# Another buffer for the level 1 mask of a blocked triangular inverse

## The chip, the cores and the metric

The kernel runs on one core of one Trainium2 chip. The metric is the device time of one execution in microseconds; of several executions the median counts. Engines are named as the profile names them: PE is TensorE, DVE VectorE, ACT ScalarE, POOL GpSimd, SP SyncE, whose queue issues nearly all transfers.

## The reference, cut to what matters

The reference is one step of a hybrid trunk: two layers, for 128 context tokens (stream s = 0) and 128 latent tokens (s = 1). Every layer normalises, projects, runs four head groups side by side (gated DeltaNet, retention, attention, short convolution), projects back, and then runs a mixture of 32 experts. The part that matters here is the gated DeltaNet, which runs forwards and backwards, and whose update needs the inverse of a triangular matrix for each head:

```python
low = jnp.where(strict, jnp.einsum('nbhcd,nbhed->nbhce', kb, k) * decay, 0.0)
eye = jnp.eye(CHUNK, dtype=jnp.float32)
t_inv = lax.linalg.triangular_solve(eye + low, jnp.broadcast_to(eye, low.shape), left_side=True, lower=True)
u = t_inv @ (v * bt[..., None])
w = t_inv @ (kb * jnp.exp(gc)[..., None])
```

The kernel treats all 128 tokens of a stream as one triangle, so each direction has four 128 x 128 matrices to invert, one for a head.

## The kernel before, in words

The whole program is written out by hand, one instruction stream for each engine, with semaphores between them; nothing is scheduled by a tool. Each engine executes its stream in order. In each of the two layers the mixer's DeltaNet part is passed twice, for s = 0 and s = 1, so the inverse runs four times.

**The inverse.** It merges blocks of doubled size in `LEVELS` = 7 levels b = 0 to 6. A direction is called a group, g = 0 (forwards) or 1 (backwards). A group has eight buffers of 128 x 512 floats in `arena` (four heads of 128 x 128), named `group(g, part)`: part 2 holds the matrix to invert, parts 3 and 4 the inverse so far and its transpose, part 6 the mask product, part 5 the product of a level, part 1 the attention weights. A level does this:

- GpSimd (L1804) multiplies part 2 by the level's constant mask of 0 and -1 and writes part 6; it counts `inv_c`.
- TensorE (L750 through the helper's line L687, or L752 at levels 0 and 6) multiplies part 6 with part 3 into PSUM, and counts `inv_dmm`. This is called the level's product below. It waits for `inv_c` and for VectorE's last update of part 3.
- ScalarE (L1212) copies the product from PSUM to part 5, from level 1 on.
- TensorE (L783 at level 1, L687 at the levels behind it) multiplies parts 4 and 5 in both orders.
- VectorE (L1565, L1567) adds the results to parts 3 and 4.

Level 0 is simpler: its product is the masked matrix transposed, and VectorE makes part 3 from PSUM plus the identity (L1559) and part 4 from part 6 plus the identity (L1560). L1560 is the one place where VectorE reads the mask product.

**What orders the masks.** Part 6 is one buffer, so a mask waits for the readers of the one before it. At level 0 GpSimd waits for VectorE's L1527, which makes part 2. At level 1 it waits for L1560 of the same group (semaphore `inv_upd`, L1800), since L1560 reads part 6. At later levels it waits for the product of the level before (`inv_dmm`, L1803). Behind the masks of levels 2 and 3 GpSimd's queue has one more multiplication each (L1808), for the attention weights.

**What else is in TensorE's queue.** Around the first levels it has work of another kind. Behind level 0 a third of a piece of the conditioning projection (16 small products, L486, shown as x32); in the s = 1 pass two filler products (L512) in front of that. Behind the product of level 1 a small transposition (L495), in the s = 0 pass 4 more products of L486, and then L783. In the s = 0 pass 4 products of L486 also stand on both sides of the product at levels 2 to 5. ScalarE copies the conditioning row out of PSUM (L1065) in front of level 1's copies, and VectorE adds it to the parameters (L1286).

**Behind the inverse** TensorE computes the new values, the outputs and states (L795, L808, L814); then comes the output projection (L833), the second normalisation, the routing, and the experts (L898, L912). The ring of four slots that holds the projection's weights also takes the experts' weights, so SP issues the first expert transfers as pieces of the projection are done.

Of the kernel before, what the change touches and what calls it, by code (L numbers as in the profile page):

```python
# [25 lines left out]
ALU = mybir.AluOpType  # L26
AX = mybir.AxisListType

P = 128
# [4 lines left out]
HEADS, HD = 4, 64  # L34
# [147 lines left out]
def build_trunk(nc, src, dst):  # L182
    with ExitStack() as ctx:
# [65 lines left out]
        def C(name):  # L249
            return const[:, CONST[name]]  # L250
# [7 lines left out]
        def bc(ap, *shape):  # L258

            return ap.broadcast_to([P, *shape])  # L260
# [15 lines left out]
        levels = C("levels").rearrange("p (d b c) -> p d b c", d=2, b=LEVELS)  # L276
# [3 lines left out]
        def group(g, part):  # L280
            at = g0 + g * GROUP_W + part * 512
            return arena[:, at:at + 512].rearrange("p (h c) -> p h c", h=HEADS)

        tail = g0 + 2 * GROUP_W
        z = arena[:, tail:tail + 512].rearrange("p (g n) -> p g n", g=2)
# [176 lines left out]
        def _(pe):  # L462
# [9 lines left out]
            for l in range(DEPTH):  # L472
# [84 lines left out]
                for s in range(NS):  # L557
                    for cut in range(2):
                        for k in range(KT):
                            last = tok_mm(s, cut, k, h_lo, tok_hi, stop=k == KT - 1)  # L560
# [4 lines left out]
                for v in range(12):  # L565
                    u = v + TOK_UNITS
                    if u in free_of:
                        name, n = free_of[u]
# [4 lines left out]
                    for m in range(2):  # L573
                        out, tile = ps[:, proj_bank(u), m * TOK:(m + 1) * TOK], slice(m * P, (m + 1) * P)
                        for k in range(KT):
# [3 lines left out]
                            last = mm(out, low[:, k, tile], ph_hi[:, k, :], start=False, stop=k == KT - 1)  # L579
# [5 lines left out]
                for b in range(4):  # L585
                    last = mm(bank(b), C("blockones"), norm[:, b * 512:(b + 1) * 512], start=True, stop=True)
# [17 lines left out]
                for s in range(NS):  # L604
                    for j in range(2):
                        last = mm(ps[:, s, j * 256:(j + 1) * 256], natqk[:, j, s * P:(s + 1) * P],
                                  npad[:, j, s].rearrange("p i c -> p (i c)"), start=True, stop=True)
                for j in range(2):
                    last = mm(ps[:, 2, j * 256:(j + 1) * 256], natqk[:, j, P:TOK],
                              Q("ck")[:, j * 256:(j + 1) * 256], start=True, stop=True)  # L610
# [5 lines left out]
                for s in range(NS):  # L616
                    for j in range(2):
                        last = mm(ps[:, 6 + s, j * 256:(j + 1) * 256], retqk[:, 2 + j, s * P:(s + 1) * P],
                                  rpad[:, j, s].rearrange("p i c -> p (i c)"), start=True, stop=True)
# [3 lines left out]
                for j in range(2):  # L623
                    last = nc.tensor.transpose(ps[:, 5, j * P:(j + 1) * P], retqk[:, 2 + j, 0:P], ident)
# [7 lines left out]
                for b in range(3):  # L632
                    for h in range(HEADS):
                        last = nc.tensor.transpose(ps[:, b, h * P:(h + 1) * P],
                                                   nat_s[:, (b * HEADS + h) * P:(b * HEADS + h + 1) * P], ident)
# [6 lines left out]
                for j in range(2):  # L642
                    for s in range(NS):
# [5 lines left out]
                        for n, (v, p) in enumerate(parts):  # L649
                            last = mm(ps[:, 3, j * 256 + s * P:j * 256 + (s + 1) * P], v, p,  # L650
                                      start=n == 0, stop=n == len(parts) - 1)
# [31 lines left out]
                def half_blocks(out, h, left, right):  # L683

                    for c in range(2):
                        part = slice(HD * c, HD * (c + 1))
                        last = mm(ps[part, out, h * P + HD * c:h * P + HD * (c + 1)], left[:, h, part], right[:, h, part],  # L687
                                  start=True, stop=True, tile_position=(0, HD * c), skip_group_check=True)
                    return last

                for s in range(NS):
# [48 lines left out]
                    for b in range(LEVELS):  # L740
                        for g in range(2):
                            n = (s * LEVELS + b) * 2 + g + 1
                            pe.wait_ge(sem["inv_c"], rise(l, "inv_c", n))
                            if b > 0:
                                pe.wait_ge(sem["inv_upd"], rise(l, "inv_upd", inverse_count(s, b - 1, g, 0, 0)))
                            elif g == 0:
                                pe.wait_ge(sem["gr_dec"], rise(l, "gr_dec", 2 * s + 2))
                            for h in range(HEADS):
                                if 0 < b < LEVELS - 1:
                                    last = half_blocks(2 + g, h, group(g, 6), group(g, 3))  # L750
                                else:
                                    last = mm(ps[:, 2 + g, h * P:(h + 1) * P], group(g, 6)[:, h, :],  # L752
                                              group(g, 3)[:, h, :] if b else ident, start=True, stop=True)
                            last.then_inc(sem["inv_dmm"], 1)

                        i, first, count = ada_piece(s, b)
                        if b == 0:
                            if s == 1:
                                keep_busy(7, 2, slice(P, 512))
                            ada(l, i, 6 + s, range(first, first + count))  # L760
                            continue
                        if b == 1:
                            if s == 0:
                                pe.wait_ge(sem["vt_act"], rise(l, "vt_act", 1))
                            else:
                                pe.wait_ge(sem["z_dve"], rise(l, "z_dve", 1))
                            pe.wait_ge(sem["kd_dve"], rise(l, "kd_dve", 1))
                            ada_transpose(l, ADA_FIRST + 2 + 2 * s, 7 - s)
                        now = count if b == LEVELS - 1 else count // 2
                        if now:  # L770
                            ada(l, i, 6, range(first, first + now))
                        for g in range(2):
                            m = (s * (LEVELS - 1) + b - 1) * 2 + g + 1
                            pe.wait_ge(sem["inv_dev"], rise(l, "inv_dev", m))
                            pe.wait_ge(sem["inv_upd"], rise(l, "inv_upd", inverse_count(s, b - 1, g, 1, 0)))
                            for out, left, right in ((4 + g, group(g, 4), group(g, 5)), (g, group(g, 5), group(g, 4))):
                                if out >= 4 and b == LEVELS - 1:
                                    continue
                                for h in range(HEADS):
                                    if 1 < b < LEVELS - 1:  # L780
                                        last = half_blocks(out, h, left, right)
                                    else:
                                        last = mm(ps[:, out, h * P:(h + 1) * P], left[:, h, :], right[:, h, :], start=True, stop=True)  # L783
                                last.then_inc(sem["inv_umm"], 1)
                        if now < count:
                            ada(l, i, 6, range(first + now, first + count))
                        elif count:
                            pe.wait_ge(sem["ada_dve"], ADA_TURN[l, i - 1])
                            ada_transpose(l, i, 7)
# [944 lines left out]
        def _(pool):  # L1734
            G = nc.gpsimd
# [3 lines left out]
            for l in range(DEPTH):  # L1739
# [49 lines left out]
                for s in range(NS):  # L1789
                    for b in range(LEVELS):  # L1790
                        for g in range(2):
                            n = (s * LEVELS + b) * 2 + g + 1

                            if b == 0:
                                pool.wait_ge(const_rest, 16)
                                pool.wait_ge(const_in, 32)
                                pool.wait_ge(sem["gr_dec"], rise(l, "gr_dec", 2 * s + g + 1))
                            if b == 1:
                                pool.wait_ge(const_in, 32)
                                pool.wait_ge(sem["inv_upd"], rise(l, "inv_upd", inverse_count(s, 0, g, 1, 0)))  # L1800
                            elif n > 2:
                                pool.wait_ge(const_in, 32)
                                pool.wait_ge(sem["inv_dmm"], rise(l, "inv_dmm", n - 2))  # L1803
                            G.tensor_tensor(group(g, 6), group(g, 2), bc(levels[:, g, b, :].unsqueeze(1), HEADS, P), ALU.mult)\  # L1804
                             .then_inc(sem["inv_c"], 1)
                        if b in (2, 3):

                            G.tensor_tensor(group(b - 2, 1), group(b - 2, 1), bc(upto[b - 2].unsqueeze(1), HEADS, P), ALU.mult)\  # L1808
                             .then_inc(sem["gr_attn"], 1)
                    if s == 0:  # L1810
                        pool.wait_ge(const_in, 32)
                        pool.wait_ge(sem["gs_st"], rise(l, "gs_st", 1))
                        pool.dma_start(dst["s_gdn"][l],
                                       state[:].rearrange("p d j n -> p (d j n)")).then_inc(state_out, 16)
# [163 lines left out]
```

## Time and profile before

| | |
|---|---|
| median of three runs | 1064.94 us (1064.58 to 1068.01) |
| the profiled execution's own time | 1066.11 us |
| its span, first to last instruction | 1064.3 us |
| mean granted clock of PE, of full speed | 0.942 |
| PE busy | 886.5 us (83%) |
| DVE busy | 350.9 us (33%) |
| ACT busy | 220.8 us (21%) |
| POOL busy | 106.0 us (10%) |
| line L1804, the masks | 56 instructions, 59.9 us |

A busy share is a mean over stages with different limits, so it says little here: the stage of the inverse is some 30 us long, four times, and is read from its own timeline. Matmuls are pipelined and their ends are modelled. In the trace an fp32 product is two MATMUL instructions, so the 8 products of a 128 x 128 level for both groups show as x16. A timeline row merges neighbouring instructions of one line and engine; the text in brackets at its end is the engine's idle time in front of it and what ended that.

### The profile page before, as it was taken

The numbers are of one execution on the slowest core, as the hardware profiler recorded it, in microseconds if no ns is written. First come the engines' busy times: TensorE is split into PE (matmuls) and PEld (weight loads), VectorE is DVE, ScalarE is ACT, GpSimd is POOL, SyncE is SP. The second block draws the span as 40 slices with busy tenths as digits, with TensorE's granted clock in tenths as the row PEclk, the third lists the DMA queues.
The fourth block names the chain that finished last, engine by engine and source line by source line (L and its number), as shares of the span: only waits on it lengthen the run. The fifth ranks groups of instructions, "written<-read, shape, count | busy, mean of one in ns | idle before, by whom it ended". The sixth has DMA issues, their size and how long they took to land.

```text
span 1064.3 us, 20633 instructions
## 1 busy us (share of the span) xinstructions
PE 886.5 (83%) x9384; PEld 680.6 (64%) x9384; DVE 350.9 (33%) x683; ACT 220.8 (21%) x392; POOL 106.0 (10%) x109
## 2 busy tenths in 40 slices
PE   4799988989999766766789999999899987667775
PEld 4699866878776434434449995687877644434442
DVE  0546555455142000000046746655512400000002
ACT  2434441212121000000034445121202200000000
POOL 0000112423001000000010003151500100000000
PEclk9799999999989988888989999999999998888989
DMA  9984583120387999999996546000409499999996
GB/s 385 424 347 164 231 356 152 74 76 9 117 357 289 422 420 420 421 421 420 420 429 269 195 161 248 6 2 6 160 22 424 187 421 422 421 421 420 422 421 255
DMA packets 33242, 299.08 MB, mean 281 GB/s; under 512 B 1792, under 2 KB 2048, under 8 KB 4992
## 3 DMA queue, kind: packets, MB, share of 16 engines
q1 hardware_dynamic: 32736, 296.67, 67.8%
q8 instruction: 76, 1.25, 0.5%
q0 software_dynamic: 416, 1.05, 0.3%
q14 instruction: 14, 0.11, 0.0%
HBM read 295.61 MB, written 2.10 MB: 280 GB/s over the span
## 4 chain that ended last, share of the span: by engine, by line
PE 54%; DMA 34%; DVE 6%; ACT 3%; issue 2%; POOL 0%; SPq 0%; DVEq 0%; POOLq 0%; ACTq 0%
DMA ring_all<-in_moe 32%; PE ps L898 8%; PE ps L833 5%; PE ps L579 4%; PE ps L577 4%; PE ps L578 4%; PE ps L687 4%; PE ps L486 3%; DMA ring<-in_ada_w 3%; PE ps L536 2%; PE ps L783 2%; PE ps L512 2%; PE ps L876 1%; PE ps L752 1%; PE ps L912 1%
## 5 line engine op out<-in xcount | busy, mean ns | idle before, releaser
L898 PE MATMUL ps<-ring_all,arena 128*32 128x256 f32 x2048 | 150.8, 460 | 98.1 <-DMA ring_all<-in_moe 96.8
L898 PEld LDWEIGHTS ps<-ring_all,arena 128*32 128x32 f32 x2048 | 81.8, 131 | 165.4 <-DMA ring_all<-in_moe 81.0
L579 PE MATMUL ps<-arena_r,ring_r 128*128 128x256 f32 x384 | 108.7, 283 | 0.0
L577 PE MATMUL ps<-arena_r 128*128 128x256 f32 x384 | 107.9, 281 | 0.0
L578 PE MATMUL ps<-hT_r,arena_r 128*128 128x256 f32 x384 | 106.6, 278 | 0.0
L1700 DVE TENSOR_TENSOR arena<-ps,arena 128x256 f32<-128x256 f32 x16 | 6.8, 424 | 296.0 <-ACT arena L1252 296.0
L486 PE MATMUL ps<-ring,condp 128*32 128x128 f32 x1536 | 56.0, 297 | 21.1 <-DMA ring<-in_ada_w 17.0
L1325 DVE TENSOR_TENSOR ring_r<-ring,arena_r 128x2048 fp32r<-128x2048 f32 x24 | 54.8, 2291 | 54.2 <-ACT arena_r L1094 54.0
L578 PEld LDWEIGHTS ps<-hT_r,arena_r 128*128 128x128 f32 x384 | 72.1, 188 | 0.0
L577 PEld LDWEIGHTS ps<-arena_r 128*128 128x128 f32 x384 | 72.1, 188 | 0.0
L579 PEld LDWEIGHTS ps<-arena_r,ring_r 128*128 128x128 f32 x384 | 71.8, 187 | 0.0
L1252 ACT ACTIVATE arena<-ps 128x256 f32<-128x256 f32 x16 | 6.1, 383 | 302.9 <-PE ps L898 302.9
L912 PE MATMUL ps<-ring_all,arena 128*32 128x512 f32 x512 | 58.7, 595 | 10.6 <-DVE arena L1704 7.8
L1804 POOL TENSOR_TENSOR arena<-arena,const 128x512 f32<-128x512 f32 x56 | 59.9, 1089 | 64.9 <-PE ps L687 26.6
L876 PEld LDWEIGHTS ps<-arena 128*128 128x128 f32 x512 | 58.4, 192 | 7.8 <-issue 7.8
L687 PE MATMUL ps<-arena 128*64 128x64 f32 x1664 | 56.4, 224 | 8.1 <-POOL arena L1804 4.8
L486 PEld LDWEIGHTS ps<-ring,condp 128*32 128x32 f32 x1536 | 45.4, 119 | 27.4 <-issue 20.7
L876 PE MATMUL ps<-arena 128*128 128x128 f32 x512 | 61.4, 278 | 0.4 <-issue 0.3
L512 PE MATMUL ps<-const 128*128 128x512 f32 (+1 forms) x132 | 61.5, 598 | 0.0
L687 PEld LDWEIGHTS ps<-arena 128*64 128x64 f32 x1664 | 51.6, 138 | 14.2 <-POOL arena L1804 5.9
L926 PEld LDWEIGHTS ps<-arena 128*128 128x128 f32 x256 | 47.3, 190 | 19.2 <-ACT arena L1258 13.4
L926 PE MATMUL ps<-arena 128*128 128x256 f32 x256 | 59.5, 386 | 0.0
(281 smaller groups left out, 1119.5 us busy)
## 6 DMA issues: line engine op xcount, KB each, us to landing
ring_all<-in_moe SPq DMA_DIRECT2D x46, 4096.0 KB, 24.4
ring<-in_ada_w SPq DMA_DIRECT2D x16, 3072.0 KB, 11.0
ring<-in_w_feat SPq DMA_DIRECT2D x8, 3072.0 KB, 20.1
ring_all<-in_moe SPq DMA_DIRECT2D x4, 2048.0 KB, 22.8
ring<-in_w_tok SPq DMA_DIRECT2D x2, 2112.0 KB, 26.3
ring<-in_w_out SPq DMA_DIRECT2D x2, 2048.0 KB, 8.5
ring<-in_w_out SPq DMA_DIRECT2D x4, 1024.0 KB, 8.4
param<-in_param SPq DMA_DIRECT2D x2, 1280.0 KB, 17.2
```

What stands on the lines that cost most here:

```text
L486: last = mm(ps[j:j + 32, bank_in, column:column + P], condp[:, k, lead:lead + 32], slot[:, k * 768 + m * P:k * 768 + (m + 1) * P], start=u ...
L512: mm(ps[:, bank_out, cols], ident, const[:, cols], start=cols.start == 0, stop=True, skip_group_check=True)
L577: mm(out, hi, ph_hi[:, k, :], start=k == 0, stop=False)
L578: mm(out, hi, h_lo[:, k, :], start=False, stop=False)
L579: last = mm(out, low[:, k, tile], ph_hi[:, k, :], start=False, stop=k == KT - 1)
L687: last = mm(ps[part, out, h * P + HD * c:h * P + HD * (c + 1)], left[:, h, part], right[:, h, part], start=True, stop=True, tile_position= ...
L876: last = mm(ps[:, 5 + half, k * P:(k + 1) * P], ht[:, s, at:at + P], sel_cols[:, s, q * P:(q + 1) * P], start=s == 0, stop=s == 1)
L898: last = mm(ps[rows, 4, w * FF:(w + 1) * FF], xg[:, q % 2, k, rows], gate_rows(w, e, k), start=k == 0, stop=k == KT - 1, tile_position=(0, ...
L912: last = mm(ps[rows, 5 + half, :], act_t[:, kk * P + CAP * e:kk * P + CAP * (e + 1)], down_rows(kk, e, half), start=kk == 0, stop=kk == 1, ...
L926: last = mm(ps[:, f // 2, (f % 2) * TOK:(f % 2 + 1) * TOK], ysb[:, f * P:(f + 1) * P], sel_t[:, q % 2, :], start=q == 0 and f % 2 == 0, st ...
L1325: tt(tiles768(ring_r[slot][:], cols), tiles768(ring[slot][:], cols), pw_hi[v % 2], ALU.subtract).then_inc(sem["p_lo"], 1)
L1804: G.tensor_tensor(group(g, 6), group(g, 2), bc(levels[:, g, b, :].unsqueeze(1), HEADS, P), ALU.mult)\
```

## The change

Level 1's mask product goes to part 5 instead of part 6. Part 5 is the buffer into which ScalarE copies the product of level 1 once that product has been computed from the mask. TensorE reads the level 1 mask from there. On GpSimd the wait of level 1 falls away: its masks follow those of level 0 in its queue without a wait. Level 2's mask, the next one written to part 6, now waits for L1560 in place of level 1's product; levels 3 to 6 wait as before.

```diff
+        def merge_mask(g, b):
+
+            return group(g, 5 if b == 1 else 6)
...
                                 if 0 < b < LEVELS - 1:
-                                    last = half_blocks(2 + g, h, group(g, 6), group(g, 3))
+                                    last = half_blocks(2 + g, h, merge_mask(g, b), group(g, 3))
...
-                            if b == 1:
+                            if b == 2:
                                 pool.wait_ge(const_in, 32)
                                 pool.wait_ge(sem["inv_upd"], rise(l, "inv_upd", inverse_count(s, 0, g, 1, 0)))
-                            elif n > 2:
+                            elif n > 2 and b != 1:
                                 pool.wait_ge(const_in, 32)
                                 pool.wait_ge(sem["inv_dmm"], rise(l, "inv_dmm", n - 2))
-                            G.tensor_tensor(group(g, 6), group(g, 2), bc(levels[:, g, b, :].unsqueeze(1), HEADS, P), ALU.mult)\
+                            G.tensor_tensor(merge_mask(g, b), group(g, 2), bc(levels[:, g, b, :].unsqueeze(1), HEADS, P), ALU.mult)\
                              .then_inc(sem["inv_c"], 1)
```

## Rows read from the trace of the kernel before

**Rows 1.** The chain that ended last: start us, us, what

```profile
149.55 2.79 issue
...
174.15 1.89 PE ps L704 x16
...
193.88 1.08 PE ps L687 x32
...
333.15 20.11 DMA ring_all<-in_moe
...
730.34 3.49 PE ps L704 x16
...
758.11 1.25 issue
```

**Rows 2.** L1804: GpSimd idle until L1560; TensorE idle until L1804 (us, times)

```profile
  DVE arena L1560: 17.7, 8
...
  PE ps L687: 4.8, 6
```

**Rows 3.** Timeline, layer 0, s=0: start us, us, instruction, [idle before]

```profile
179.09 2.14 POOL L1804 TENSOR_TENSOR arena<-arena,const 128x512 f32<-128x512 f32 x2 [4.18 <-DVE arena L1527]
...
183.10 0.68 DVE L1560 TENSOR_TENSOR arena<-arena,const 128x512 f32<-128x512 f32 x1
...
183.28 1.08 PE L486 MATMUL ps<-ring,condp 128*32 128x128 f32 x32
183.70 0.68 DVE L1559 TENSOR_TENSOR arena<-ps,const 128x512 f32<-128x512 f32 x1
183.93 1.09 POOL L1804 TENSOR_TENSOR arena<-arena,const 128x512 f32<-128x512 f32 x1 [2.69 <-DVE arena L1560]
184.31 1.26 DVE L1560 TENSOR_TENSOR arena<-arena,const 128x512 f32<-128x512 f32 x1
...
185.08 0.69 PE L687 MATMUL ps<-arena 128*64 128x64 f32 x16 [0.71 <-POOL arena L1804]
185.71 3.18 POOL L1804 TENSOR_TENSOR arena<-arena,const 128x512 f32<-128x512 f32 x3 [0.69 <-DVE arena L1560]
...
186.86 0.69 PE L687 MATMUL ps<-arena 128*64 128x64 f32 x16 [1.09 <-POOL arena L1804]
...
187.47 0.48 PE L495 MATMUL ps<-const,adarow 128*128 128x12 f32 x2
...
188.47 5.06 PE L783 MATMUL ps<-arena 128*128 128x128 f32 x32
```

**Rows 4.** Timeline, layer 0, s=1

```profile
234.79 1.08 PE L486 MATMUL ps<-ring,condp 128*32 128x128 f32 x32
...
235.80 0.69 PE L687 MATMUL ps<-arena 128*64 128x64 f32 x16
...
236.53 0.60 ACT L1212 ACTIVATE arena<-ps 128x512 f32<-128x512 f32 x1 [0.32 <-PE ps L687]
...
237.07 0.69 PE L687 MATMUL ps<-arena 128*64 128x64 f32 x16 [0.58 <-POOL arena L1804]
...
237.68 0.39 PE L495 MATMUL ps<-const,adarow 128*128 128x12 f32 x2
...
237.93 3.82 PE L783 MATMUL ps<-arena 128*128 128x128 f32 x32
```

**Rows 5.** Timeline, layer 1, s=0

```profile
693.12 1.08 PE L486 MATMUL ps<-ring,condp 128*32 128x128 f32 x32
...
697.31 0.39 PE L495 MATMUL ps<-const,adarow 128*128 128x12 f32 x2
...
697.99 3.84 PE L783 MATMUL ps<-arena 128*128 128x128 f32 x32
```

**Rows 6.** Windows: stretch, us, busy by engine, PEclk, DMA, GB/s

```profile
188.00:191.00 3.00, 3.00 (x20) 2.62 (x21) 0.51 (x2) 0.18 (x1) 1.94 (x2) 0.50 0.95 404
698.00:702.00 4.00, 4.00 (x44) 3.79 (x40) 2.20 (x4) 0.02 (x1) 1.78 (x2) 1.00 0.00 0
```

## The prediction, made blind

> **What bounds the kernel now.** I read the chain that ended last first, because a wait is worth only what it adds to that chain. From the convolution of the first layer to the output projection the chain is almost unbroken TensorE work, and behind the projection it turns into the expert weights' transfers, the first of them at 333.15 [rows 1]. The reader should see that both halves hang together: the expert transfers write over the slots that the projection reads, so they are issued as its pieces are consumed, and whatever the mixer saves in front of the projection moves the whole of what follows. No transfer sets the pace inside the inverse.
>
> Next I read who waits for the mask line, L1804. GpSimd stands 17.7 us, 8 times, behind VectorE's L1560, and TensorE stands 4.8 us, 6 times, behind the mask [rows 2]. Eight is two groups in four passes (two layers, two streams s), so this is level 1 alone; later levels' masks keep TensorE waiting nowhere.
>
> Then I read the timeline of one pass, layer 0, s = 0 [rows 3]. GpSimd makes level 0's two masks from 179.09 to 181.23 and has nothing to do until 183.93. There it makes level 1's mask of group 0, once L1560 has copied level 0's mask out of the same buffer. L1560 of group 1 takes 1.26 us instead of 0.68, and only behind it (185.57) comes the mask of group 1, at 185.71. TensorE's first level 1 product waits 0.71 us and its second 1.09 us. The chain passes through just these, L1560 and then L1804. The s = 1 pass has more TensorE work in front and only the second product waits, 0.58 us [rows 4]. Layer 1 repeats both patterns [rows 5], which makes the six waits.
>
> **The change, part by part.** What is removed is a wait: level 1's masks no longer stand behind L1560. No instruction is added or taken away, no DMA moves, and the queue of SP is not touched. On GpSimd's own queue the two level 1 masks move ahead of the wait on L1560; that wait now stands in front of level 2's masks, and behind it are queued level 2's masks and the multiplication of L1808.
>
> *Masks.* The two of level 0 take 2.14 us together, so four run from 179.09 to about 183.33; level 1's are ready at 182.3 and 183.3, before TensorE can want them.
>
> *TensorE in s = 0.* The level 1 product can start when its queue gets there. The block of L486 (x32) begins at 183.28; in the pass where no wait follows, such a block occupies 234.79 to 235.80, 1.01 us [rows 4]. So the product starts at 184.29. Its other operand, VectorE's L1559 of group 1, ends at 184.38, ahead of group 1's half. Both groups without a wait take 1.08 us (level 2's row at 193.88 [rows 1]), so L495, next in the queue, comes at 185.37 and not at 187.47: **2.10 us**. In layer 1: 693.12 + 1.01 + 1.08 = 695.21 against 697.31 [rows 5], again **2.10 us**.
>
> *TensorE in s = 1.* The first product stays at 235.80; both end after 1.08 us, so L495 comes at 236.88 instead of 237.68, and L783 0.25 us later, at 237.13. ScalarE's copy of group 0, which L783 needs, ends at the same 237.13 (236.53 + 0.60). L783 started at 237.93: **0.80 us** [rows 4]. Layer 1's s = 1 pass has the same rows once more, with the same gaps: **0.80 us**.
>
> *Clock.* In layer 0, s = 0, the granted clock falls to 0.50, which is 1.2 GHz instead of 2.4, from 188 to 191, right behind the thin stretch in which TensorE waits for the masks. L495 to L783 takes 1.00 us there and 0.68 in layer 1, where the clock stays at 1.00; L783 takes 5.06 against 3.84 [rows 3, 5, 6]. With the thin stretch gone I take the fall to be gone too: 0.32 + 1.22 = **1.54 us**. Bounds: zero, if it stays, and 1.54. I take the upper end, since the row of layer 1 that shows the same instructions without a fall is the nearest. Against it speaks that layer 1 had the same thin stretch without a fall, so the cause is not settled by it.
>
> *Level 2's masks,* the wait's new place: L1560 of group 0 still ends near 183.9, group 1's near 185.7, so the masks end near 186.9 and L1808 near 188.0. The level 2 product, at 193.88 before, would be at about 190.2: 3 us of cover. If that cover were gone, the old wait would be back one level later. Level 3's masks wait for level 2's product, as before.
>
> *VectorE and GpSimd side by side.* L1560 of group 1, with both operands in the state buffer, runs 1.26 us under a mask; L1560 of group 0, with no mask running, 0.68; L1559, one operand in PSUM, keeps 0.68 under a mask [rows 3]. In the changed order the last level 1 mask still runs when L1560 of group 0 begins, 183.10 to 183.33. Counting by the rows, L1560 ended 0.55 us behind the mask that covered it (183.93 + 1.09 = 185.02, and 185.57), so here it ends at 183.88, 0.1 us late, and L1559 of group 1 at about 184.5. Group 1's product wants it at 184.29 + 0.54 = 184.83. I take zero; the bound is a whole mask, 1.09 us, below as a rival.
> The Trainium skill, SBUF — State Buffer, in SBUF: two separate sides, says that such a VectorE operation and a GpSimd operation take the shared ports as a lock for the whole instruction, and the other one blocks. This speaks against the change, as it puts a mask where none ran; by that rule alone the sum would be that of the lock rival below. The trace agrees, by 1.26 against 0.68.
>
> **Sum:** 2 x 2.10 + 2 x 0.80 + 1.54 = 7.34 us, against the profiled execution's own 1066.11 (span 1064.3 and 1.8 around it): 1058.8. The median of the three runs is 1.17 us lower. If ordinary executions lack that fall of the clock, the sum against the median is 1064.94 - 5.80 = 1059.1, so the two agree within 0.4.
>
> **The rivals.**
> *The clock moves.* All quiet stretches of TensorE come 2 to 7 us earlier, and falls of the clock may go or appear behind them. Price from L704: 3.49 us in layer 1 behind one, 1.89 in layer 0 without, so 1.60 [rows 1]. One fewer gives 1057.2; two more give 1062.0. For it: one of two equal thin stretches had a fall. Against: the runs shown lie within 3.4 us. Chance 0.15, of which 0.10 for the slower side.
> *The lock costs a mask.* L1560 of group 0 loses a whole 1.09 us; L1559 of group 1 then ends at 185.47 instead of 184.38, and group 1's product starts 0.64 us after 184.83, in both s = 0 passes: 1.3 us less gain, 1060.1. In s = 1 TensorE comes later (236.34) than even the delayed L1559. For it: the 1.26. Against: only 0.23 us of overlap by the rows. Chance 0.10.
> *Nothing arrives.* The change doesn't do what it says, since another wait of the level 1 product or of L783 is met at the same time as the mask was, or the transfers at the end swallow it: 1064.9. For it: several waits meet there. Against: L1559, L1560 and the copy all have their ends in the rows, and the expert transfers' issue follows TensorE. Chance 0.06.
> *Slower, by TensorE's code.* Twice in the chain TensorE stands for over 1 us while nothing that the profile shows holds it: 2.79 us at 149.55 and 1.25 us at 758.11 [rows 1], the second beside a full weight transfer. A TensorE that runs ahead of its instruction supply meets such a gap. One of 2.79 in each of the four passes costs 11.2 and ends at 1069.9, slower; it decides only with all four, as three (8.4) give 1067.1. Against: three of the four passes show none of that size. Chance 0.04.
>
> **How the numbers follow.** The forecast has 0.65, with a range of its own of 1057.2 to 1060.5 (its clock term at zero against the profiled time gives 1060.3). I count 0.3%, 3.2 us, as what a measurement can tell from no change. Faster: 0.65 + 0.10 + 0.12 of the clock's 0.15 = 0.87. Same: 0.06 + 0.03 = 0.09. Slower: 0.04. The range ends low at 1056.0, which is 1057.2 less the 1.17 by which the median lies below the profiled time, and high at 1062.0, the clock's two more falls; about 0.06 lies under it and 0.12 over it.
>
> **What would show it.** Right: the four masks of L1804 in one stretch of some 4.2 us; no TensorE wait for L1804 at all, against 4.8 us; L495 1.0 to 1.2 us behind the start of the level 1 product in s = 0; L783 at 3.8 us in all four passes with a granted clock of 1.00; L1560 of group 0 at 0.7 to 0.9 us; GpSimd's first wait on L1560 in front of level 2. Later levels keep their 3.8 and 3.3 us of period, and the projection starts some 6 to 7 us earlier in all. Wrong: a wait of TensorE for L1559, L1560 or the mask at level 2; a mean mask above 1.1 us; falls of the clock behind 215 or 725 that were not there; larger gaps named "issue"; or a mixer that ends earlier and expert transfers that do not.

## The result, and the profile after

The changed kernel takes 1055.71 us as a median of six runs (1052.3 to 1059.86); the kernel before, run beside it, 1066.52 (1064.58 to 1069.93). The ratio is 0.9892, with a 95% interval of 0.9867 to 0.9917: about 11 us faster, where 7.3 were forecast. The median lies 0.3 us under the low end of the predicted range (1056.0 to 1062.0); later runs of the same kernel, with a median of 1056.64 and a single one of 1056.8, lie inside it. The profiled execution took 1056.14 us, with a span of 1054.2.

In the changed kernel the lines behind 283 have moved by four: the mask is L1808, the half-block product L691, L1564 and L1563 are VectorE's two updates of level 0, L787 the two products of level 1, L490 and L499 the conditioning work, L708 and L714 the first products of a pass, L1546 and L1556 two more VectorE lines (L1542 and L1552 before). The timeline of layer 0, s = 0, which answers to [rows 3]:

```profile
179.28 4.24 POOL L1808 TENSOR_TENSOR arena<-arena,const 128x512 f32<-128x512 f32 x4 [5.81 <-DVE arena L1531]
...
183.29 0.77 DVE L1564 TENSOR_TENSOR arena<-arena,const 128x512 f32<-128x512 f32 x1
...
183.46 1.08 PE L490 MATMUL ps<-ring,condp 128*32 128x128 f32 x32
...
184.21 1.10 POOL L1808 TENSOR_TENSOR arena<-arena,const 128x512 f32<-128x512 f32 x1 [0.69 <-DVE arena L1564]
...
184.47 1.15 PE L691 MATMUL ps<-arena 128*64 128x64 f32 x32
...
185.56 0.39 PE L499 MATMUL ps<-const,adarow 128*128 128x12 f32 x2
...
186.23 3.84 PE L787 MATMUL ps<-arena 128*128 128x128 f32 x32
```

Four masks stand in one stretch of 4.24 us. Both groups of the level 1 product follow the L490 block without a gap, and L499 comes 2.10 us behind the start of that block, where it took 4.19 [rows 3]. GpSimd's next wait on L1564 now stands in front of level 2's masks, the first of them the row at 184.21. The view of line L1808, which answers to [rows 2], has under "who waited for it" nothing at all:

```profile
  DVE arena L1564: 9.0, 8
...
who waited for it (us, times):
```

The s = 1 pass of layer 0 answers to [rows 4]:

```profile
226.74 0.86 DVE L1546 TENSOR_TENSOR arena<-arena 128x256 f32<-128x256 f32 x1
...
227.53 1.57 DVE L1556 TENSOR_TENSOR arena<-arena 128x512 f32<-128x512 f32 x1
...
229.25 0.69 DVE L1563 TENSOR_TENSOR arena<-ps,const 128x512 f32<-128x512 f32 x1 [0.15 <-PE ps L756]
...
231.33 1.08 PE L490 MATMUL ps<-ring,condp 128*32 128x128 f32 x32
...
232.34 1.15 PE L691 MATMUL ps<-arena 128*64 128x64 f32 x32
...
233.42 0.39 PE L499 MATMUL ps<-const,adarow 128*128 128x12 f32 x2
```

L499 follows the start of L490 by 2.09 us and not 2.89: 0.80 gained. The reader should also look at the three VectorE rows. In the kernel before, the first two of them are these, in the same pass; the section on the hardware comes back to them:

```profile
230.20 0.42 DVE L1542 TENSOR_TENSOR arena<-arena 128x256 f32<-128x256 f32 x1
...
230.55 0.68 DVE L1552 TENSOR_TENSOR arena<-arena 128x512 f32<-128x512 f32 x1
```

**Where the time went.** In the mixers the stretches of TensorE's queue between two of its rows have the same length in both profiles to 0.02 us, but for a few, so the whole difference of the two profiled executions, 1066.11 - 1056.14 = 9.97 us, can be laid out:

| where | us |
|---|---|
| L490 (L486) to L499 (L495), four passes: 2.09 + 0.80 + 2.10 + 0.80 | 5.79 |
| L787 comes 0.05 to 0.06 us later behind L499 in s = 1, and takes 0.01 to 0.02 longer | -0.14 |
| falls of the clock: 5.25 us in the mixers and routings before, 3.18 after | 2.07 |
| the gap named "issue" in layer 1, s = 1, levels 2 to 6 | 0.47 |
| before the first projection (a first weight transfer and the clock there) | 1.43 |
| the rest, experts included | 0.35 |

The chain that ended last, of the changed kernel, shows two of the rows that make up the third line. To be compared with [rows 1]: the fall at L704 in layer 1 (3.49 us at 730.34) is gone, and one stands at the first pass of layer 0, where there was none (1.89 at 174.15). This last one, and the 1.43 us of the table's fifth row, lie ahead of the edited masks (179.28); the two profiles of the kernel before differ there too, so they are not the change's doing.

```profile
172.70 3.42 PE ps L708 x16
...
723.71 1.89 PE ps L708 x16
...
749.12 0.98 issue
```

### The profile page after: what moved, and what is told of

Its sections match the earlier page's. It is cut to its first block, busy times and chain, and to the rows that moved or that the text cites. A ratio compares the mean times of both kernels' runs of the same rounds, so it can differ in the third digit from the quotient of the medians.

```text
span 1054.2 us, 20625 instructions
## 1 busy us (share of the span) xinstructions
PE 881.3 (84%) x9384; PEld 675.6 (64%) x9384; DVE 353.5 (34%) x683; ACT 220.2 (21%) x392; POOL 106.8 (10%) x109
## 4 chain that ended last, share of the span: by engine, by line
PE 55%; DMA 34%; DVE 5%; ACT 3%; issue 2%; SPq 0%; DVEq 0%; POOL 0%; ACTq 0%; POOLq 0%
DMA ring_all<-in_moe 32%; PE ps L902 8%; PE ps L837 5%; PE ps L583 4%; PE ps L581 4%; PE ps L582 4%; PE ps L691 4%; PE ps L490 3%; DMA ring<-in_ada_w 3%; PE ps L540 2%; PE ps L787 2%; PE ps L516 2%; PE ps L756 1%; PE ps L880 1%; PE ps L812 1%
## 5 line engine op out<-in xcount | busy, mean ns | idle before, releaser
L490 PE MATMUL ps<-ring,condp 128*32 128x128 f32 x1536 | 53.2, 287 | 21.9 <-DMA ring<-in_ada_w 17.8
L1808 POOL TENSOR_TENSOR arena<-arena,const 128x512 f32<-128x512 f32 x56 | 60.6, 1103 | 56.6 <-PE ps L691 27.2
L490 PEld LDWEIGHTS ps<-ring,condp 128*32 128x32 f32 x1536 | 42.9, 115 | 28.3 <-issue 21.0
L837 PE MATMUL ps<-hT,ring 128*128 128x256 f32 x256 | 56.1, 380 | 2.3 <-DVE hT L1595 2.3
L691 PE MATMUL ps<-arena 128*64 128x64 f32 x1664 | 55.3, 224 | 3.0 <-DVE arena L1569 1.4
```

Source lines behind the costliest of these rows:

```text
L490: last = mm(ps[j:j + 32, bank_in, column:column + P], condp[:, k, lead:lead + 32], slot[:, k * 768 + m * P:k * 768 + (m + 1) * P], start=u ...
L837: last = mm(ps[:, f // 2, (f % 2) * TOK:(f % 2 + 1) * TOK], slot[:, at:at + P], hT[:, k, :], start=k == 0, stop=k == KT - 1)
L1808: G.tensor_tensor(merge_mask(g, b), group(g, 2), bc(levels[:, g, b, :].unsqueeze(1), HEADS, P), ALU.mult)\
```

## The experiments

**The same comparison again.** No edit.

> The changed kernel once more, unaltered, beside more runs of the kernel before. Theory A (the four waits are worth 5.8 us in every execution, and the clock falls behind the thin stretches cost on average another 1 to 3 us, so that the true gain is 7 to 9): 7 to 9 us under before. Theory B (the gain is 5.8 to 7.3 and the 11 us of the first comparison were scatter): 5.5 to 7.3. Theory C (something beyond the inverse got faster in every execution, the first stage or the expert transfers): 10 to 12.

Measured: 1056.64 us as a median, ratio 0.9910 (0.9887 to 0.9933), which is 9.6 us (7.1 to 12.0). So the excess over the waits was no scatter of the first comparison: theory B's 5.5 to 7.3 is nearly excluded. The interval holds theory A's 7 to 9 and theory C's 10 to 12, so this run does not choose between them; what the profiles say of C stands under "The sum" below.

**Halves.** The change in one stream only; the edit for s = 0, against the changed kernel (the other half is its mirror image):

```diff
-            return group(g, 5 if b == 1 else 6)
+            return group(g, 5 if b == 1 and s == 0 else 6)
...
-                            if b == 2:
+                            if b == (2 if s == 0 else 1):
...
-                            elif n > 2 and b != 1:
+                            elif n > 2 and not (b == 1 and s == 0):
```

> The change in the two s = 0 passes alone; s = 1 masks as before. Waits alone: 2 x 2.10 = 4.2 us under before. Theory A: 5.5 to 7.5, since both thin stretches that can pull the clock down lie in s = 0. Theory B: 4.2 to 5.7. Theory C: 4.2 plus whatever the other stage gives, up to 9. TensorE waits for the mask twice only, 1.2 us in all.

> The change in the two s = 1 passes alone. All theories on the waits: 2 x 0.80 = 1.6 us under before; theory A and B 1.0 to 2.2; theory C up to 5. VectorE's L1546 and L1556 of the changed kernel run under the masks here as there (0.4 to 1.1 and up to 1.6 us), and if that lateness reached TensorE, the gain would be under 1 us.

Measured: s = 0 alone 0.9921 (0.9900 to 0.9942), 8.4 us (6.2 to 10.7); s = 1 alone 0.9986 (0.9968 to 1.0005), 1.5 us with an interval from 0.5 us slower to 3.4 faster. TensorE's waits for the mask fall from 4.8 us to 1.2 and to 3.6, as each half should leave them. The s = 1 half agrees with its waits of 1.6. The s = 0 half has 4 us more than its waits of 4.2, and its interval excludes the waits alone. The excess belongs to s = 0, as far as these intervals go.

The profile of the s = 1 half, whose s = 0 passes are those of before, shows how dear a fall behind the thin stretch can be. In layer 1 its level 1 products, L787 behind the waits, take 6.41 us instead of 3.84. This is their row in its timeline:

```profile
698.81 6.41 PE L787 MATMUL ps<-arena 128*128 128x128 f32 x32
```

And this is that stretch in its windows (columns as in [rows 6]), with the granted clock at 0.50, 1.2 GHz, throughout:

```profile
698.00:704.00 6.00, 6.00 (x34) 5.58 (x34) 1.55 (x3) 0.39 (x1) 2.06 (x2) 0.50 0.01 3
```

**Filling the thin stretch.** The kernel before, with products whose result nobody reads in TensorE's waits; the waits stay.

```diff
                             n = (s * LEVELS + b) * 2 + g + 1
+                            if b == 1 and s == 0:
+                                keep_busy(4, 1, slice(P, 3 * P) if g == 0 else slice(0, 512))
+                            elif b == 1 and g == 1:
+                                keep_busy(4, 1, slice(P, 3 * P))
                             pe.wait_ge(sem["inv_c"], rise(l, "inv_c", n))
```

> The kernel before, all its waits kept, with filler products of TensorE (into a free PSUM bank) inside the level 1 waits: about 0.5 and 0.9 us in s = 0, 0.5 us in s = 1. The stretch is no longer thin, so only the clock can change. So far the changed kernel lies 10.3 us under before as a mean of all runs, the s = 0 half alone 8.6, the s = 1 half 1.3, against waits of 5.8, 4.2 and 1.6. Theory A (the excess of 4.4 in s = 0 is the clock, which falls behind the thin stretch, 2.2 us a pass on average): 3.5 to 5 us under before, with L783 at 3.8 us and a granted clock of 1.00 behind level 1 in all passes. Theory B (scatter): within 1 us of before. Theory D (the excess is not the clock but something that comes earlier with the waits gone, such as the layer's transfers): within 1 us of before.

Measured: 0.9997 (0.9980 to 1.0014), no difference. L783's counterpart takes 3.82 to 3.84 us in all four passes, as theory A wants, but the time does not fall as it asks: its 3.5 to 5 us are excluded, so the excess as a whole is not the clock behind the thin stretch. The interval reaches 2.1 us under before, so a gain of 1.54 us, the prediction's term, is not excluded by this run. What its profile has is a fall elsewhere, at the start of layer 1's s = 1 pass, where the kernel before has one too. In its chain this is the row of L704 in layer 1, s = 1 (it answers to 3.49 in [rows 1]):

```profile
731.29 3.36 PE ps L704 x16
```

**The wait without the gain.** The changed buffer, and GpSimd's old wait in front of level 1:

```diff
-                            if b == 2:
+                            if b in (1, 2):
                                 pool.wait_ge(const_in, 32)
                                 pool.wait_ge(sem["inv_upd"], rise(l, "inv_upd", inverse_count(s, 0, g, 1, 0)))
```

> The changed buffer with the old wait: level 1's mask goes to part 5, but GpSimd still waits for L1560 of its group in front of it. If the wait is the cause, TensorE waits some 4.8 us, 6 times, for the mask again and the time is before's within 1.5 us. If the buffer by itself mattered (another place in the memory), it would stay near the changed kernel's, 8 to 10 us under before. Theory A also expects a fall of the clock in one or both of the s = 0 passes of its profile, between 3 and 7 us long, with 1.5 to 3 us of cost each.

Measured: 1.0006 (0.9990 to 1.0022). The view of the mask's line has the waits of [rows 2] again, 17.8 against 17.7 us for GpSimd and the same 4.8 for TensorE:

```profile
  DVE arena L1564: 17.8, 8
...
  PE ps L691: 4.8, 6
```

So the gain hangs on the wait; by the place of the buffer the time moves by less than 2.4 us either way, and nothing can be told from zero. Its s = 0 passes show no fall behind level 1; the falls that it has in the mixers lie at the starts of both s = 1 passes, with a short one at layer 1's routing.

**Filling other waits of the changed kernel.** One filler more in front of every pass, one in front of L812, one more in front of the projection:

```diff
-                keep_busy(7, 2)
+                keep_busy(7, 3)
                 pe.wait_ge(sem["ret_out"], rise(l, "ret_out", 1))
...
                     if s == 1:
+                        keep_busy(0, 1)
...
+                    keep_busy(0, 1, slice(0, 2 * P))
                     pe.wait_ge(sem["vn_dve"], rise(l, "vn_dve", 2 * s + 2))
...
-                keep_busy(0, 2)
+                keep_busy(0, 3)
```

> The changed kernel, with filler products in other waits of TensorE in the same part: one more in front of each pass (1.04 to 1.09 us of idle time there), one in front of L808's counterpart (0.58), one more in front of the projection (1.1). Theory A: falls of the clock at the start of the passes, which cost 1.5 to 1.6 us each where they occur, get rarer; 1 to 4 us under the changed kernel. Theory B and D: no difference, or slower by up to 1 us where a filler outlasts its wait.

Measured: 1055.62 us, ratio to before 0.9897 (0.9874 to 0.9921), beside 1055.71 and 1056.64 of the changed kernel. No difference can be told. Its one profile has no fall at the start of any pass, but keeps the one at the routing of layer 0. A version that is clearly better than the changed kernel did not come out of this.

**Late, but busy.** By now the profiles suggested another reading, theory E: what counts is how late the later quiet stretches come. Two kernels test it against theory F, that the excess belongs to the waits. One takes the changed kernel and gives the s = 0 passes their lateness back as filler, with TensorE busy; the other takes the kernel before and makes it later still, by 1.3 us.

```diff
                             last.then_inc(sem["inv_dmm"], 1)
+                        if b == 1 and s == 0:
+                            keep_busy(4, 2)
+                            keep_busy(4, 1, slice(0, P))
```

> The changed kernel, with about 2.1 us of filler products of TensorE behind the level 1 product in the two s = 0 passes. It has none of the waits, TensorE is busy all through, and everything behind comes as late as in the kernel before. Theory E (the excess of 4.4 us over the waits comes from where the later quiet stretches fall, the start of the last s = 1 pass and the routing: shifted by 2 us they escape the clock's fall): the falls at the start of the second layer's s = 1 pass (1.4 to 1.6 us) and at its routing (0.4 to 1.5 us) come back, and the time is 1 to 4 us under before. Theory F (the excess belongs to the waits themselves, however they act): the filler costs its 4.2 us and no more, 5.5 to 7 us under before.

```diff
                             last.then_inc(sem["inv_dmm"], 1)
+                        if b == 1 and s == 0:
+                            keep_busy(4, 1)
+                            keep_busy(4, 1, slice(0, 192))
```

> The kernel before with all its waits, and about 1.3 us of filler products behind the level 1 product in the two s = 0 passes: more work and no wait less. Plain sum (theory F): 2.6 us slower than before. Theory E: the later quiet stretches move by 1.3 us against the clock's falls, the falls at the start of the second layer's s = 1 pass and at its routing go, and the time is between 2 us faster and 1 us slower than before, in spite of the added work.

Measured: the first 0.9983 (0.9968 to 0.9998), 1.8 us under before (0.2 to 3.4), so theory F's 5.5 to 7 is excluded and theory E's 1 to 4 holds. The filler put L783's counterpart 1.94 us later in each pass, 3.9 in all, but the median rose by 7 to 8 us over the changed kernel's. In its profile the fall at the start of layer 1's s = 1 pass is back, beside others. Its chain, the rows of L708 in layer 1, s = 0 and s = 1:

```profile
681.06 3.49 PE ps L708 x16
...
728.88 3.52 PE ps L708 x16
```

And the second of them in its windows, at a granted clock of 0.50 with TensorE busy all the time:

```profile
729.00:732.00 3.00, 3.00 (x16) 3.00 (x16) 1.12 (x4) 0.20 (x3) 0.00 (x0) 0.50 0.16 49
```

The second: 1.0003 (0.9991 to 1.0015). Its filler puts L783's counterpart 1.19 us later in each pass, 2.4 in all, and the time rises by 0.3 us (-1.0 to 1.6). Theory F's 2.6 lies outside; theory E's -2 to 1 holds. But its one profile doesn't show where the other 2 us went: the routing's fall of layer 1 is down to 0.09 us, the one at the start of the s = 1 pass is still there, and one behind level 1 has come, 5.0 us of falls in all, no fewer than in the other profiles with all of before's waits. The time speaks for E, the place that E named does not.

**Two more profiles.**

> The kernel before, unaltered, for one more profile. Theory E: a fall of the clock at the start of the second layer's s = 1 pass and a shorter one at its routing again. Behind the level 1 wait of s = 0 a fall in some executions only.

> The changed kernel, unaltered, for one more profile. Theory E: no fall of the clock at the start of the second layer's s = 1 pass and none at its routing.

Measured in single runs: 1062.96 us for the kernel before and 1056.8 for the changed one. The first contradicts its expectation. It has no fall at the start of layer 1's s = 1 pass and none at its routing, and it is the faster of the two profiled executions of that kernel. In its chain the row of L704 in layer 1, s = 1, to be put beside 3.49 in [rows 1], is:

```profile
729.26 1.89 PE ps L704 x16
```

The second behaves as expected. All profiles can be put side by side. Most falls cost 1.5 to 1.7 us, those at layer 1's routing often less, and one 3.1. The numbers are the excess of a stretch of TensorE's rows over its shortest in any profile:

| profile | at the start of layer 0, s = 0, ahead of the edit | later in layer 0 | at the start of layer 1, s = 0 | behind its level 1 | at the start of layer 1, s = 1 | at its routing | sum, us |
|---|---|---|---|---|---|---|---|
| before | 0.00 | 3.15 | 0.01 | 0.00 | 1.63 | 0.46 | 5.25 |
| before, again | 1.63 | 1.60 | 0.01 | 0.00 | 0.00 | 0.01 | 3.25 |
| old wait kept | 0.00 | 1.66 | 0.01 | 0.00 | 1.64 | 0.55 | 3.86 |
| thin stretch filled | 1.63 | 1.58 | 0.01 | 0.00 | 1.64 | 0.36 | 5.22 |
| before, 1.2 us later | 1.63 | 0.01 | 0.01 | 1.61 | 1.68 | 0.09 | 5.03 |
| s = 1 half | 1.63 | 0.03 | 1.68 | 3.12 | 1.69 | 1.53 | 9.68 |
| changed, busy and late | 0.00 | 2.13 | 1.64 | 0.01 | 1.64 | 0.01 | 5.43 |
| s = 0 half | 1.64 | 0.06 | 0.00 | 0.01 | 0.00 | 0.00 | 1.71 |
| changed | 1.63 | 1.53 | 0.01 | 0.01 | 0.00 | 0.00 | 3.18 |
| changed, again | 0.00 | 0.02 | 1.69 | 0.01 | 0.01 | 0.02 | 1.75 |
| changed, the second comparison | 0.00 | 0.01 | 1.69 | 0.01 | 0.01 | 0.01 | 1.74 |
| changed, other waits filled | 0.00 | 1.54 | 0.01 | 0.01 | 0.01 | 0.00 | 1.57 |

Where the s = 0 pass of layer 1 is late, whether by a wait or by filler, the start of the s = 1 pass has the fall in six profiles of seven; where it is not, in none of five, one of which has a filler in that very wait. The place was picked from the first profiles. Of the four taken after theory E was written down, two bore E out there (busy and late, changed again) and two did not (before again, before 1.2 us later).

**The clock of all runs.** The granted clock is on record for every run and not only for the profiled ones. Here is its mean over each kernel's runs, beside that of the kernel before in the same comparison; the last column is what the mean time gained beyond the waits (5.65 us for the whole change, 4.2 and 1.45 for its halves, the small loss in s = 1 taken off) and in spite of the filler of the two busy kernels (3.88 and 2.38 us).

| kernel | runs | mean granted clock | of before, beside it | further gain, us |
|---|---|---|---|---|
| changed, the second comparison | 6 | 0.9442 | 0.9389 | 4.2 |
| s = 0 half | 6 | 0.9438 | 0.9389 | 4.2 |
| changed, other waits filled | 6 | 0.9443 | 0.9397 | 4.9 |
| before, 1.2 us later | 12 | 0.9422 | 0.9404 | 2.0 |
| changed, busy and late | 12 | 0.9407 | 0.9404 | 0.3 |
| s = 1 half | 12 | 0.9408 | 0.9389 | -0.3 |
| old wait kept | 12 | 0.9392 | 0.9397 | -0.2 |
| thin stretch filled | 12 | 0.9389 | 0.9397 | -0.2 |

The three kernels with a further gain of 4 to 5 us have 0.005 more of the clock, the others 0.002 more at most; a difference of two such means is uncertain by about 0.001. The full speed that this 0.005 gives back, 0.005 x 1060 = 5.3 us, is an upper estimate of what it is worth, since the mean also counts stretches in which TensorE waits for the experts' transfers, 20.11 us at 333.15 alone [rows 1]. So the further gain goes along with the clock in the ordinary executions as well, and the clock is large enough to carry it. That it carries all of it is not shown.

## Why the prediction was right and wrong

**The waits: right.** 2.10 us in each s = 0 pass and 0.80 in each s = 1 pass were worked out, and L499 comes earlier by 2.09, 0.80, 2.10 and 0.80. The kernel that keeps the wait and changes only the buffer loses the whole gain, so the wait is the cause.

**Level 2's masks: right.** The last is done near 187.1 and L1812 near 188.1; the level 2 product starts at 190.36, so the cover of some 3 us is there, and nobody waits for the line any more.

**VectorE under the mask: right in s = 0.** L1564 of group 0 takes 0.77 us instead of 0.68, the 0.1 us that was counted. In s = 1 masks and VectorE lengthen each other, and the mean mask rises from 1.089 to 1.103 us, just over the 1.1 that the prediction named as a sign of being wrong; it cost TensorE nothing.

**The clock term: the step that failed.** The prediction took "2 x 2.10 + 2 x 0.80 + 1.54", the last for the fall behind the thin stretch of layer 0. In the two profiles that it speaks of it came true: L783 there takes 3.84 us and not 5.06. But one fall at one place was the wrong size for what the clock did. In the five profiles with these waits unfilled in both s = 0 passes, ten passes in all, a fall stands behind level 1 three times; in the first four profiles of the table it is worth 1.54 us once, 0.4 on average. The other falls lie elsewhere, and the prediction held them in a rival, "the clock moves", with 0.05 for one fall fewer and 0.10 for the slower side.

What the runs showed in its place: the first four profiles, which have before's waits and no more lateness than it, have 4.4 us of falls on average, the last four, with the whole change, 2.1 (the s = 1 half, an extreme one, not counted). Of these 2.3 us, 1.2 lie at the start of layer 1's s = 1 pass, 0.3 at the routing behind it, 1.2 in layer 0 behind the edit and 0.4 ahead of it, which is chance; 0.8 goes the other way, falls at the start of layer 1's s = 0 pass that two of the last four have. So the clock gives the edit 1.9 us in these profiles, and with four on either side, whose sums run from 3.3 to 5.3 and from 1.6 to 3.2, this is rough. That it is not chance as a whole is shown by the times: the busy and late kernel has none of the waits and loses the further gain. Why the falls get fewer is open; lateness matters, but E's own forecasts of the places came true in part only.

**The sum.** Waits less the small loss in s = 1, 5.65; falls 2.3; the stretch with the gap named "issue" in layer 1, s = 1, which in the first four profiles is 0.55 to 0.84 us over its shortest and in the last four 0.08 to 0.28, another 0.45. That makes 8.4, inside the interval of the second comparison (7.1 to 12.0) and just under that of the first (8.9 to 14.2). The eight profiles themselves differ by 9.0 on average; of what the sum leaves, 0.4 lies ahead of the first pass of layer 0 and 0.2 in the two expert stages, too little for theory C; and 0.4 of the 8.4 is the fall ahead of the edit. The term "issue" goes with s = 1: the s = 0 half has 0.52 there, the s = 1 half 0.00. The prediction had put it at nothing. No run shows what makes this gap. The projection of layer 1 starts 9.47 us earlier (781.08 against 771.61), not the 6 to 7 forecast. Profiled executions and ordinary ones may not have the falls equally often; what is left, 1 to 2 us, is not settled.

**The base.** The sum was taken from the profiled 1066.11, and in the comparisons the kernel before has 1065.6 to 1066.7, so the base was sound: the forecast of 1058.8 missed by the gain, and not by the base. The median of the three runs shown, 1064.94, was some 1 us low. That the first median missed the range by 0.3 us and the repeats did not is scatter; what the forecast missed in all of them is 2 to 4 us of the gain.

**The rivals.** The lock did not cost a mask in s = 0. TensorE's code gap did not grow as it ran ahead, but shrank. "Nothing arrives" did not come about, as the experts' transfers start earlier by what the mixer saves: 4.24 us in layer 0 (333.15 against 328.91), 9.9 in layer 1.

## What to carry to other kernels

A buffer that is free at the right time can be worth a wait: look for a buffer whose next writer can run only once the operand put there has been read. Work the gain out from the one queue that the stage runs on, term by term, and it comes out to a tenth of a microsecond; but a stage that ends earlier also moves every later quiet stretch of TensorE, and a fall of its clock that comes or goes there (1.5 to 1.7 us mostly) is worth about as much as one of the waits (2.10 and 0.80). So give the clock a term with a range for the whole rest of the program and not for the edited stretch alone, and test it with a kernel that is equally late and busy.

## What the runs showed of the hardware

**A quiet stretch alone does not decide a fall of the clock.** At the start of layer 1's s = 1 pass the two profiles of the kernel before have the same rows with the same gaps: 1.04 us of idle time, then 0.9 us of products of four columns. In one of them the granted clock then stands at 0.50, which is 1.2 GHz, and L704 takes 3.49 us; in the other it stays at 1.00 and L704 takes 1.89. The plainest sign that time is not simply added up here are the two busy kernels: 3.9 us of filler cost 7 to 8 us on the one, 2.4 us cost 0.3 on the other.

**VectorE and GpSimd hold each other up in more places than one.** In s = 1 the two added masks run beside VectorE's L1546 and L1556, both with two operands in the state buffer. In the changed kernel L1546 takes up to 1.11 us instead of 0.42, L1556 up to 1.57 instead of 0.68, and the masks themselves up to 1.32 instead of at most 1.10. VectorE's idle time in front of L1563 falls from 1.48 to 0.15 us in layer 0. The prediction looked only at L1560. It had no effect on TensorE, since L1563 of group 1 ends at 231.14 and the product that needs it begins at 232.34. The Trainium skill (SBUF — State Buffer, in SBUF: two separate sides) describes the port pair that the two engines share as an exclusive lock, held for a whole instruction. These rows agree with it in that the instructions of both engines lengthen where they overlap, VectorE's by up to 0.89 us and the masks by up to 0.22.
